# Four output banks, an earlier row store, a later second norm and row tables split between two engines

**Profile.** One profiled execution on the slowest core, in us unless ns is written; L12 is line 12 of the kernel. 1 busy time (PEld: TensorE's weight loads), 2 busy tenths in 40 slices (PEclk: granted clock), 3 DMA queues, 4 the chain that ended last, 5 costly groups with the idle time before them and its releaser, 6 DMA issues.

```text
span 1349.5 us, 25886 instructions; the slowest of 8 cores (1321.7 to 1349.5 us)
## 1 busy us (share of the span) xinstructions
PE 1046.1 (78%) x7882; PEld 694.2 (51%) x7882; DVE 685.1 (51%) x1199; ACT 685.9 (51%) x1105; POOL 614.0 (45%) x727
## 2 busy tenths in 40 slices
PE   2455457878888878555999999999987989684874
PEld 1122124444555555444777777777765767451431
DVE  1687788777989887571222222222211212115786
ACT  3767778888888783102333333333322433223774
POOL 6676775555543235114444444444433444211564
PEclk9766788899999999657999999999997999887997
DMA  8998999999998999999999999999999899967994
GB/s 174 182 141 142 146 141 141 140 140 142 156 190 144 142 153 177 179 166 199 194 228 222 218 222 218 209 223 228 226 229 203 191 222 206 257 138 287 304 272 156
DMA packets 80869, 258.09 MB, mean 191 GB/s; under 512 B 24023, under 2 KB 30935, under 8 KB 63328
## 3 DMA queue, kind: packets, MB, share of 16 engines
q0 software_dynamic: 53920, 142.47, 68.5%
q1 hardware_dynamic: 26816, 113.96, 26.6%
HBM read 432.78 MB, written 111.15 MB: 403 GB/s over the span
## 4 chain that ended last, share of the span: by engine, by line
PE 42%; DMA 21%; DVE 14%; issue 10%; ACT 7%; POOL 4%; DVEq 1%; ACTq 0%; POOLq 0%; SPq 0%
PE ps L778 17%; PE ps L795 8%; DMA yscr<-sb_R 8%; DMA sb_R<-wall,sb_R 7%; DVE sb_R L1186 3%; PE ps L496 2%; PE ps L756 2%; DMA sb_R<-w_in 2%; PE ps L517 2%; PE ps L660 2%; DMA sb_R<-sb_R 2%; PE ps L841 1%; DVE sb_R L1274 1%; POOL sb_R L1716 1%; DMA sb_R<-ident 1%
## 5 line engine op out<-in xcount | busy, mean ns | idle before, releaser
L778 PE MATMUL ps<-sb_R 128*128 128x256 bf16 x3008 | 352.6, 276 | 36.6 <-DMA sb_R<-wall,sb_R 35.1
L778 PEld LDWEIGHTS ps<-sb_R 128*128 128x128 bf16 x3008 | 296.3, 99 | 92.4 <-issue 38.3
L1896 POOL DMA_INDIRECT yscr<-sb_R x94 | 95.0, 1011 | 314.4 <-DVE sb_R L1633 305.0
L1625 DVE TENSOR_TENSOR sb_R<-sb_R,ps 128x512 bf16<-128x512 f32 x94 | 64.5, 688 | 276.6 <-PE ps L778 250.1
L795 PE MATMUL ps<-sb_R 128*128 128x512 bf16 x752 | 177.7, 378 | 3.0 <-DVE sb_R L1625 3.0
L1633 DVE COPY sb_R<-ps 128x512 f32<-128x512 f32 x94 | 65.1, 692 | 200.0 <-PE ps L795 116.6
L1079 ACT ACTIVATE sb_R<-ps 128x512 f32<-128x512 f32 x94 | 55.9, 601 | 175.9 <-PE ps L778 174.8
L1086 ACT COPY sb_R<-ps 128x512 f32<-128x512 f32 x94 | 55.9, 594 | 161.5 <-PE ps L795 99.7
L1073 ACT COPY sb_R<-ps 128x1024 bf16<-128x1024 bf16 x94 | 90.7, 1017 | 80.9 <-PE ps L756 80.9
L1881 POOL DMA_INDIRECT sb_R<-h2scr,sb_R x94 | 97.8, 1040 | 62.3 <-DVE sb_R L1602 30.7
L795 PEld LDWEIGHTS ps<-sb_R 128*128 128x128 bf16 x752 | 70.2, 97 | 73.8 <-issue 5.7
(11 more groups left out here) (253 smaller groups left out, 2019.5 us busy)
## 6 DMA issues: line engine op xcount, KB each, us to landing
sb_R<-wall POOLq DMA_DIRECT2D x51, 1024.0 KB, 21.8
sb_R<-wbf SPq DMA_DIRECT2D x39, 1024.0 KB, 16.4
wbf<-wall POOLq DMA_DIRECT2D x30, 1024.0 KB, 31.0
sb_R<-xin SPq DMA_DIRECT2D x48, 512.0 KB, 18.1
sb_R<-yscr SPq DMA_DIRECT2D x16, 1024.0 KB, 8.2
wbf<-wrun POOLq DMA_DIRECT2D x9, 1024.0 KB, 41.0
xscr<-sb_R SPq DMA_DIRECT2D x16, 512.0 KB, 11.8
sb_R<-xscr SPq DMA_DIRECT2D x16, 512.0 KB, 12.4
```

The costliest lines, as they stand in the source:

```text
L778: ins = pe.matmul(bank(b)[:, q * 256:(q + 1) * 256], lhsT=w_[:, c, f * P:(f + 1) * P], rhs=hTs[s % 2][:, c, :], start=(c == 0), stop=(c == 7))
L1896: pool.indirect_dma_start(y_d, bass.IndirectOffsetOnAxis(ap=didx[:, blk:blk + 1], axis=0), Yb[k % NY], None, bounds_check=breg(2 * T_OWN - ...
```

**Old kernel.**

| | before |
|---|---|
| median time, us | 1337.93 |
| profiled execution, us | 1351.02 |
| its span (slowest core), us | 1349.5 |
| TensorE busy, us | 1046.1 |
| VectorE busy, us | 685.1 |
| ScalarE busy, us | 685.9 |
| GpSimd busy, us | 614.0 |
| mean of a GpSimd power (L1706), ns | 775 |
| token mixing ends, us of the span | about 563 |
| first transpose of the experts, us | 621 |
| tail begins, us | about 1228 |

**Computes.**

```python
proj = rmsnorm(x, g_mix) @ w_in                    # q | k | v | lru_x | lru_gate
attn = sliding_window_attention(q, k, v, sinks)    # group A, 512 wide
lru  = rg_lru(conv(lx)) * gelu(lg)                 # group B, 512 wide
mix  = concat([rmsnorm(attn), rmsnorm(lru)])
x = x + mix @ w_out
h2 = rmsnorm(x, g_ffn)
x = x + hierarchical_moe(h2, ...)                  # top-1 group of 4, then top-2 of its 8 experts
gate = sigmoid(rmsnorm(x, g_ple) @ w_ple_gate)
x = x + gate * (p @ w_ple_proj)
return rmsnorm(x, g_final)
```

**Change tried.** The last output products (`outA` of tiles 14 and 15, `outL` of tiles 13 to 15) go to banks 4, 5 and 6, 7 instead of 2 and 0. `store_h` of a tile is issued one slot sooner. In the tail, `zsq2`, `zrs2` and `zfin` of tiles 0 to 12 come one iteration later, so tile 12's fall into the same iteration as tile 13's. In the dispatch, the row tables of even groups (buffer 0) are made on ScalarE as relu(1 - |iota - r|) with four activations and one wide one, from a negated copy `nrf`; those of odd groups stay on VectorE, which keeps all column tables.

```diff
--- before.py
+++ after.py
@@ -282,7 +282,7 @@
         cmp2 = cmpt.rearrange("p (b e) -> p b e", b=NOVF)
         ebf = Z(NOVF)
         slots = Z(2 * NT); sli = Z(2 * NT, I32); qi = Z(2 * NT, I32); ri = Z(2 * NT, I32)
-        qf = Z(2 * NT); rf = Z(2 * NT)
+        qf = Z(2 * NT); rf = Z(2 * NT); nrf = Z(2 * NT)
         slots3 = slots.rearrange("p (t k) -> p t k", t=NT)
         OHr = [a.rearrange("p t e -> p (t e)").rearrange("p (j n) -> p j n", j=4) for a in (gef, Ssl)]
         OHq = [Z(4 * NB).rearrange("p (j n) -> p j n", j=4) for _ in range(2)]
@@ -315,7 +315,9 @@
         z_a2, z_out, z_mul, z_h3, z_sg = l_uu.later(NU), l_bt.later(NU), l_scan.later(NU), l_ea.later(NU), l_gi.later(NU)
         z_pg, z_pp, z_sq2 = l_ga.later(NU), l_gx.later(NU), l_ra.later(NU)
         z_h3d, z_add = ev("z_h3d"), ev("z_add")
+        d_oab, d_oha = l_gc.later(NT), l_gg.later(NT // 2)
         ADD0 = 13
+        norms = lambda k: ([k - 1] if 0 <= k - 1 < ADD0 else []) + ([k] if ADD0 <= k < NT else [])
         z_ms2, z_rs2 = o_ms.later(NT), o_rs.later(NT)
         c_dve, c_act, c_fold = ev("c_dve"), ev("c_act"), ev("c_fold")
         xnL = [land(f"xnL{i}") for i in range(4)]
@@ -351,6 +353,8 @@
 
         cast_slot = {5: [4], 9: [6], 13: [8], 16: [10], 18: [12], 20: [14], 22: [16], 24: [18], 26: [20], 28: [22], 30: [25], 31: [27], 33: [29]}
         SB, TB, VB, KB = (4, 5), 6, 7, 1
+        oAb = lambda i, dh: SB[dh] if i >= 14 else (2, 0)[dh]
+        oLb = lambda i, dh: (TB, VB)[dh] if i >= 13 else (2, 0)[dh]
         lxb = lambda u: 4 if u < 14 and u % 2 else 2
 
         with nc.Block() as block:
@@ -408,8 +412,8 @@
                         store_x(s - 25)
                     if 0 <= s - 20 < 16:
                         load_r(s - 20)
-                    if 0 <= s - 27 < 16:
-                        store_h(s - 27)
+                    if 0 <= s - 26 < 16:
+                        store_h(s - 26)
                     if 8 <= s + 8 < 32:
                         load_x(s + 8)
 
@@ -688,7 +692,7 @@
                     if 0 <= s - 19 < 16:
                         attv(s - 19, 3)
                     if 0 <= s - 22 < 16:
-                        outA(s - 22, 0, 2)
+                        outA(s - 22, 0, oAb(s - 22, 0))
                     if 0 <= s - 18 < 16:
                         score(s - 18, 3)
                     if 0 <= s - 25 < 16:
@@ -698,13 +702,13 @@
                     if (s - 23) % 4 == 0 and 0 <= (s - 23) // 4 < 4:
                         yss((s - 23) // 4)
                     if 0 <= s - 22 < 16:
-                        outA(s - 22, 1, 0)
+                        outA(s - 22, 1, oAb(s - 22, 1))
                     if 0 <= s - 18 < 16:
                         probT(s - 18, 1)
                     if 0 <= s - 23 < 16:
-                        outL(s - 23, 0, 2)
+                        outL(s - 23, 0, oLb(s - 23, 0))
                     if 0 <= s - 23 < 16:
-                        outL(s - 23, 1, 0)
+                        outL(s - 23, 1, oLb(s - 23, 1))
                     if 0 <= s - 18 < 16:
                         attv(s - 18, 0)
                     if 0 <= s - 24 < 16:
@@ -739,6 +743,8 @@
                 take(5)
                 for g in range(NT // 2):
                     pe.wait_ge(*d_oh.at(g))
+                    if g % 2 == 0:
+                        pe.wait_ge(*d_oha.at(g // 2))
                     for j in range(4):
                         ins = pe.matmul(bank(5)[:, 0:NB], lhsT=OHr[g % 2][:, j, :], rhs=OHq[g % 2][:, j, :],
                                         start=(g == 0 and j == 0), stop=(g == NT // 2 - 1 and j == 3))
@@ -1065,6 +1071,16 @@
                 act.activation(p1, p1, AF.Exp).then_inc(*d_ohr.do(1))
 
 
+                act.wait_ge(*d_v.at(D_NRF))
+                for g in range(0, NT // 2, 2):
+                    if g >= 2:
+                        act.wait_ge(*d_s.at(1 + g - 2))
+                    for j in range(4):
+                        act.activation(OHr[0][:, j, :], iota, AF.Abs, bias=nrf[:, 4 * g + j:4 * g + j + 1]).then_inc(*d_oab.do(2 * g + j))
+                    act.wait_ge(*d_oab.at(2 * g + 3))
+                    act.activation(OHr[0], OHr[0], AF.Relu, scale=-1.0, bias=1.0).then_inc(*d_oha.do(g // 2))
+
+
                 def ehT(s):
                     for h in range(2):
                         act.wait_ge(*e_t.at(2 * s + h))
@@ -1151,8 +1167,8 @@
                         zsig(2 * (s - 1) + 1)
                     if s + 1 < NT:
                         zsq(s + 1)
-                    if 0 <= s - 3 < NT:
-                        zsq2(s - 3)
+                    for i in norms(s - 3):
+                        zsq2(i)
 
             @block.vector
             def vector(dve):
@@ -1428,15 +1444,15 @@
                     if (s - 24) % 4 == 0 and 0 <= (s - 24) // 4 < 4:
                         yms((s - 24) // 4)
                     if 0 <= s - 23 < 16:
-                        addA(s - 23, 1, 0)
+                        addA(s - 23, 1, oAb(s - 23, 1))
                     if 0 <= s - 24 < 16:
-                        addL(s - 24, 0, 2)
+                        addL(s - 24, 0, oLb(s - 24, 0))
                     if 0 <= s - 2 < 32:
                         gated(s - 2)
                     if 0 <= s - 4 < 32:
                         bterm(s - 4)
                     if 0 <= s - 24 < 16:
-                        addL(s - 24, 1, 0)
+                        addL(s - 24, 1, oLb(s - 24, 1))
                     if 0 <= s - 6 < 8:
                         wfold(s - 6)
                     if 0 <= s - 4 < 32:
@@ -1466,7 +1482,7 @@
                     if 0 <= s - 19 < 16:
                         attn_out(s - 19)
                     if 0 <= s - 22 < 16:
-                        addA(s - 22, 0, 2)
+                        addA(s - 22, 0, oAb(s - 22, 0))
                     if 0 <= s - 18 < 16:
                         rowmax(s - 18, 3)
 
@@ -1577,8 +1593,11 @@
                 dve.tensor_scalar(qi, sli, 7, None, ALU.arith_shift_right).then_inc(*nxt())
                 dve.tensor_scalar(ri, sli, 127, None, ALU.bitwise_and).then_inc(*nxt())
                 dve.wait_ge(*after())
+                dve.tensor_copy(rf, ri).then_inc(*nxt())
                 dve.tensor_copy(qf, qi).then_inc(*nxt())
-                dve.tensor_copy(rf, ri).then_inc(*nxt())
+                dve.wait_ge(*d_v.at(dn[0] - 2))
+                dve.tensor_scalar(nrf, rf, -1.0, None, ALU.mult).then_inc(*nxt())
+                assert dn[0] - 1 == D_NRF, dn[0]
                 dve.wait_ge(*after())
                 bg = lambda ap2, n: ap2.unsqueeze(2).to_broadcast([P, 4, n])
                 bi = lambda ap1, n: ap1.unsqueeze(1).to_broadcast([P, 4, n])
@@ -1586,7 +1605,8 @@
                     z, lo = g % 2, g * 4
                     if g >= 2:
                         dve.wait_ge(*d_s.at(1 + g - 2))
-                    dve.tensor_tensor(OHr[z], bi(iota, P), bg(rf[:, lo:lo + 4], P), ALU.is_equal).then_inc(*nxt())
+                    if z:
+                        dve.tensor_tensor(OHr[z], bi(iota, P), bg(rf[:, lo:lo + 4], P), ALU.is_equal).then_inc(*nxt())
                     for j in range(4):
                         ins = dve.tensor_scalar(OHq[z][:, j, :], iota[:, 0:NB], qf[:, lo + j:lo + j + 1], tokv[:, lo + j:lo + j + 1], ALU.is_equal, ALU.mult)
                     ins.then_inc(*d_oh.do(g))
@@ -1688,8 +1708,8 @@
                         zmul(2 * (s - 1) + 1)
                     if ADD0 <= s - 1 < NT:
                         zaddv(s - 1)
-                    if 0 <= s - 4 < NT:
-                        zfin(s - 4)
+                    for i in norms(s - 4):
+                        zfin(i)
 
             @block.gpsimd
             def gpsimd(pool):
@@ -1957,14 +1977,14 @@
                         zrs(s)
                     if 0 <= s - 1 < ADD0:
                         zadd(s - 1)
-                    if 0 <= s - 3 < NT:
-                        zrs2(s - 3)
+                    for i in norms(s - 3):
+                        zrs2(i)
                 pool.wait_ge(*outS.at(NT - 1))
 
 
 
 C_DER, C_MASK0, C_WLX, C_SIN, C_COS, C_NSIN, C_KD, C_MASK1, C_WRT, C_WOUT, C_STATE = 8, 27, 16, 34, 40, 41, 45, 46, 54, 62, 63
-D_GEX, D_P1, D_LAST = 8, 32, 72
+D_GEX, D_P1, D_NRF, D_LAST = 8, 32, 57, 69
 
 
 def make_in_maps(inp):
```

**Outcome.** New time over old: 0.9955, so close to no change.

The changed kernel takes 1333.85 us (median of 6 runs, 1330.13 to 1336.64); the kernel before, run beside it, 1340.62 us. The ratio is 0.9955 with a 95% interval of 0.9934 to 0.9977: 6.0 us less, between 3.1 and 8.8. The profiled execution took 1333.33 us. In three of the executions counted in the ratios further down one die ran at a lower granted clock (0.86 to 0.88 in the median of its cores, against about 0.90): 1344.79 and 1354.06 us of the kernel with all row tables on VectorE, and 1373.87 us of the one with two weight blocks moved.

What follows compares the result with a forecast made beforehand. Three stretches were taken to carry the change, the expert stage depending only on its start. End of mixing -3, row tables +2 and tail -3 summed to -4 us: 1334.0 us, range 1327 to 1341.

Steps and rivals of the forecast that it cites:

- The direction: Whole kernel: -4 us in sum; chances faster 0.45, within 0.3% 0.38, slower 0.17.
- the two gains: End of token mixing and tail: 3 us less at each.
- The tail: Tail: one iteration more covers most of ScalarE's 11.8 us of waits; perhaps 5 us through, about 1.7 back, net 3.
- The end of mixing: End of token mixing: products run back to back; 1.2 us off each of two steps, a little at the third, 3 us.
- The adds: End of token mixing: adds, copy and router stay in order though both products run back to back; no separate size.
- The "little": End of token mixing: a little less at the third step, beside 1.2 us off each of two, 3 us together.
- The tables on ScalarE: Dispatch row tables: about 2.1 us each on ScalarE against 1.66 on VectorE; with the additional negation 1.5 to 2 us lost.
- The premise that the expert stage starts when the work ahead of it is done: Expert stage: depends only on when it starts, so a shift ahead of it should be kept; no size given.

Runs made afterwards that it cites:

- the first four of the experiments: Against the kernel before: four banks alone, 0.9974; store a slot sooner alone, 1.0005; later second norm alone, 0.9964; the change with all row tables on VectorE, 0.9974.

**Why the prediction was right.**

1334.0 us was forecast, in a range of 1327 to 1341; 1333.85 us was measured. That the two agree to 0.15 us is luck: the forecast was 4 us off a time before of 1337.93, while beside the changed kernel's runs the kernel before took 1340.62 us, and the change is 6.0 us, 0.45% (interval 0.23% to 0.66%). The direction and the two gains were forecast for the right reasons; how much of each shift reaches the time was not. The main cause is in two places, each shown by a kernel that had that part alone. **The second norm one iteration later in the tail** gave 0.36% (4.8 us; interval 0.19% to 0.53%), and **the four other banks for the last output products** gave 0.26% (3.5 us; 0.11% to 0.41%). The earlier store alone gave nothing (ratio 1.0005, 0.9993 to 1.0017).

- *The tail, forecast as 5 us gained and 1.7 returned.* The mechanism and both terms were right. The trace before has ScalarE waiting in order for the accumulating transfers, 11.8 us in seven waits (core 7, the least of the eight), ahead of the copy that TensorE needs; with the later norm alone, as in the whole change, that row is absent on the cores shown, and TensorE's wait for the copy fell from 7.7 to 11.7 us a core to 1.2 or less. The tail up to the last product fell by 5.8 us (102.4 to 96.6), and what follows the last product grew by 1.7 to 1.8 us (8.4 to 10.1 and 10.2), because one norm more queues behind the last sigmoid. About half of ScalarE's 11.8 us came through. What holds TensorE in the tail now is mostly VectorE's gate products: 9.5 us in eight waits (core 0), against 8.5 in eight before (core 7).
- *The end of mixing, forecast as 3 us: two steps of 1.2 us and a little more.* The step fell from 7.60 to 6.53 us, 1.07 where 1.2 was forecast. The adds were to stay in order on the path; in the chain after they have left it, and in return more of the products and transposes stands on it (1.73 us of group B's product where it was 1.04, 0.89 of transposes where it was 0.64). The "little" was mis-sized: the whole end of mixing became 4.7 us shorter with the banks alone (63.3 to 58.6) and 5.2 with the change. Of the 4.7 us, 2.2 came up to the router of tile 13, 1.6 from the step with the last group B product and 0.9 from the step behind that; these last two are in the main TensorE's clock (below). Only 1.6 us of it is seen at the start of the experts (116.2 against a mean of 117.8 in three kernels with the old banks, which differ by 3.4), and the time fell by 3.5 us; where the rest comes through is not shown.
- *The tables on ScalarE, forecast as 1.5 to 2 us lost.* The stretch itself grew by 1.6 us (18.3 to 19.9), as worked out: a table takes 2.0 us on ScalarE and TensorE's idle time before each pair went from 0.20 to 0.54 us. Putting this loss into the sum whole is what the traces do not bear out. The gap between the gather indices and the experts' first transpose is 4.7 us with two weight blocks queued behind the gathers instead of ahead of them, and 5.4 to 11.3 us on seven of the eight cores of the changed kernel, so there the rows came later than the tables asked. The times cannot tell: with the tables back on VectorE the kernel stood at 0.9974 of the time before (0.9935 to 1.0012), with them on ScalarE at 0.9955 (0.9934 to 0.9977); five of the seven executions behind the first number average about 0.995.
- *The premise that the expert stage starts when the work ahead of it is done, so that a shift is kept.* It holds only in part. Moving two weight blocks behind the first gathers brought the gap between the gather indices and the first transpose from 9.7 to 12.6 us (three executions with the old order) to 4.7 us. So the gathered rows were waiting in the DMA queues, and work ahead of them had slack: row tables made three times over added 10.3 us to the dispatch but 3.7 us to the start of the experts, and 6.9 us to the time.

So the total was hit closer than its terms: the two gains add up to 8.3 us where 6 were forecast before the 2 us of loss. The sum of the parts, 8.3 us, and the whole, 6.0 us (3.1 to 8.8), agree within their intervals; what the tables take of the difference, if anything, is open.

**What to carry to other kernels.**

A wait for a long transfer in an engine's ordered list stops everything behind it there: move the operation that waits one pipeline iteration later, and count what it adds behind the last product. Where a pipeline drains and other banks have become free, spread the last results over them. Before pricing work ahead of a transfer, look whether the transfer itself is waiting in a queue: a shorter or longer stretch ahead of it may count for a fraction.

**What the hardware showed that was not expected.**

**The banks also kept TensorE's clock up.** The granted clock has two levels in these records, 1.2 and 2.4 GHz, and stretches average between them. The eight matmuls of the last tile's group B product (both halves) take 1.9 us at the full level and 3.6 at the lower one; before (core 7) and after (core 1; start us, busy us):

```profile
547.90 3.61 PE L637 MATMUL ps<-sb_R 128*128 128x512 bf16 x8
```

```profile
543.89 1.90 PE L641 MATMUL ps<-sb_R 128*128 128x512 bf16 x8
```

With the old banks (before, store alone, later norm alone) they took 2.9 to 3.6 us on 23 of 24 cores; with the four banks (banks alone, after, and the change without ScalarE tables) 1.67 to 1.90 us on 20 of 24, and 2.6 to 3.1 on the other four. In the changed kernel the step from the router of tile 13 to that of tile 14, which holds this product, took 5.67 us on core 1 and 7.34 on core 0, where it ran in part at the lower level; before, 7.9 in the mean of the cores. What TensorE did in the step before the fall: it waited 1.21 us for VectorE's copy, and with the old banks 0.53 us for an add as well (core 7 before, core 0 after). That the four banks decide it, the kernel with them alone shows; that it is the wait for the add, and not another effect of the banks, is not shown. The windows of 10 us before (core 7; length of the window, busy us of each engine with counts, then the granted clock, DMA share, GB/s):

```profile
534.00:544.00 10.00, 8.30 (x51) 4.90 (x49) 6.32 (x11) 2.90 (x5) 2.33 (x4) 1.00 1.05 200
544.00:554.00 10.00, 8.02 (x32) 5.32 (x32) 4.39 (x8) 1.89 (x4) 1.78 (x3) 0.66 1.05 177
554.00:564.00 10.00, 7.62 (x40) 7.14 (x40) 3.95 (x10) 0.78 (x3) 1.82 (x3) 0.59 1.03 173
```

and after (core 0, where part of that product ran at the lower level, so the least favourable core):

```profile
528.00:538.00 10.00, 9.49 (x63) 6.44 (x62) 8.30 (x13) 2.31 (x5) 5.02 (x8) 1.00 1.03 136
538.00:548.00 10.00, 8.79 (x48) 5.72 (x47) 5.63 (x9) 1.68 (x3) 2.84 (x5) 0.83 1.04 201
548.00:558.00 10.00, 6.65 (x44) 6.09 (x42) 5.14 (x12) 2.27 (x4) 1.81 (x3) 0.79 1.06 220
```

The clock column reads 0.66 and 0.59 before, 0.83 and 0.79 after, in the last 20 us ahead of the dispatch. An earlier stretch of core 0, 518 to 528 us, reads 0.66 too; only the last steps are compared here. On these cores a wait taken out counted twice: once as itself, and once in matmuls that stayed at the full level.

**Queues of weights ahead of a small gather.** The third expert's two weight blocks are issued when the last stored rows have landed, in the kernel before about 8 us into the dispatch (core 7; start us, busy us, what ended the idle time before):

```profile
571.85 1.06 POOL L1814 DMA_DIRECT2D sb_R<-wall  x2 [15.52 <-DMA h2scr<-sb_R]
```

They land 40 to 46 us later (median of the two), and the first gather's rows come right behind them: in six executions (the kernel before, the changed one and the first four of the experiments), on the four cores of each whose trace has the landing, the experts' first transpose starts 0.4 to 1.2 us after the second block has landed, 620.2 and 620.9 us on core 7 before. So on these cores the landing of the stored rows, and not the end of the dispatch, set the start of the experts; with the four banks alone those rows landed 69.2 us after the last row maximum, against 68.8 to 70.8 with the old banks, which is why little of the 4.7 us arrived there. The Trainium skill, "DMA: Bandwidth & Descriptors", section "Issuing engines are not separate DMA queues", says that transfers started by ScalarE, SyncE or GpSimd run on the same 16 DMA engines and interleave. Here GpSimd issues both the blocks and the gathers, so the trace shows less than that: the first gather took 12.03 us (core 7, before) with the blocks in flight, and 3.61 us (core 2) when the dispatch, made 10.3 us longer, had let them land.
